# Where the value product stands among the argument blocks of a stick-breaking head

## What was changed

The value product moves from between argument blocks 2 and 3 to behind block 3; its helper function is written out in place. Instructions, operands, banks and waits stay as they are; only the order on TensorE is another.

```diff
--- before.py
+++ after.py
@@ -2504,20 +2504,6 @@
 STICK = (3, 2, 1, 0)
 
 
-def stick_out_pe(k, h, vb):
-
-    pe = k.nc.tensor
-    pe.wait_ge(*k.act_copied.at(4 * h + NT))
-    if h >= 1:
-        pe.wait_ge(*k.evacuated.at(h))
-    for q in range(NT):
-        for i in range(q + 1):
-            mm = pe.matmul(k.bank[7][:, q * HD:(q + 1) * HD],
-                           k.scr[4 * (h % 3) + i][:, (q - i) * P:(q - i + 1) * P],
-                           vb[:, i, h * HD:(h + 1) * HD], start=i == 0, stop=i == q)
-    mm.then_inc(*k.weighed.one())
-
-
 def stick_pe(k, padded, kb, vb, o):
     pe = k.nc.tensor
     for s in range(H + 2):
@@ -2533,10 +2519,8 @@
                 pe.matmul(k.bank[j][:, 0:S - j * P], kb[:, h // 2, j * P:(j + 1) * P], padded[:, h, j * P:S],
                           start=True, stop=True).then_inc(*k.scored.one())
         h = s - 1
-        for i in range(NT):
-            if i == NT - 1 and s >= 2:
-                stick_out_pe(k, s - 2, vb)
-            if 0 <= h < H:
+        if 0 <= h < H:
+            for i in range(NT):
                 n, m = S - i * P, 4 * h + i
                 bank = k.bank[4 + m % 3]
                 pe.wait_ge(*k.reduced.at(4 * h + NT))
@@ -2551,6 +2535,17 @@
                     mm = pe.matmul(bank[:, P:n], k.const("neg_before" if i else "neg_ones"),
                                    k.scr[4 * (h % 3) + i + 1][:, 0:n - P], start=False, stop=True)
                 mm.then_inc(*k.turned.one())
+        h = s - 2
+        if 0 <= h < H:
+            pe.wait_ge(*k.act_copied.at(4 * h + NT))
+            if h >= 1:
+                pe.wait_ge(*k.evacuated.at(h))
+            for q in range(NT):
+                for i in range(q + 1):
+                    mm = pe.matmul(k.bank[7][:, q * HD:(q + 1) * HD],
+                                   k.scr[4 * (h % 3) + i][:, (q - i) * P:(q - i + 1) * P],
+                                   vb[:, i, h * HD:(h + 1) * HD], start=i == 0, stop=i == q)
+            mm.then_inc(*k.weighed.one())
     pe.wait_ge(*k.evacuated.at(H))
     for i in range(NT):
         for j in range(4):
```

## The program it belongs to

```python
def stick_breaking_attention(q, k, v):
    B, H, T, dh = q.shape
    scale = dh ** -0.5
    outs = []
    for t0 in range(0, T, SB_Q_BLOCK):          # blocks of 128 queries
        t1 = t0 + SB_Q_BLOCK
        z = jnp.einsum('bhqd,bhkd->bhqk', q[:, :, t0:t1], k[:, :, :t1]).astype(jnp.float32) * scale
        causal = jnp.arange(t1)[None, :] < jnp.arange(t0, t1)[:, None]
        log_1m = jnp.where(causal, jax.nn.log_sigmoid(-z), 0.0)
        log_after = lax.cumsum(log_1m, axis=3, reverse=True) - log_1m
        w = jnp.where(causal, jnp.exp(jax.nn.log_sigmoid(z) + log_after), 0.0)
        outs.append(jnp.einsum('bhqk,bhkd->bhqd', w.astype(v.dtype), v[:, :, :t1]))
    return jnp.concatenate(outs, axis=2)
```

## Baseline

| what | us |
|---|---|
| median of 3 runs | 2846.81 (2845.99 to 2853.26) |
| the profiled execution's own time | 2845.99 |
| its span | 2844.7 |
| TensorE busy in the span | 2573.8 (90%) |
| VectorE busy | 1366.0 (48%) |
| ScalarE busy | 894.7 (31%) |
| first and last start of a score product (line 2533) | 1324.6, 1403.2 |
| first and last start of a value product (line 2515) | 1355.0, 1423.9 |

### Profiler output for the unedited kernel

The page is one execution under the profiler, slowest core; times in us unless marked ns, Lnnn a source line. Parts: engine busy times, 40 slices in busy tenths (PEclk is TensorE's granted clock), DMA queues, the critical chain, the costliest instruction groups (busy, mean ns, idle before and its releaser), DMA issues.

```text
span 2844.7 us, 33625 instructions
## 1 busy us (share of the span) xinstructions
PE 2573.8 (90%) x13257; PEld 2038.6 (72%) x13257; DVE 1366.0 (48%) x2313; ACT 894.7 (31%) x1616; POOL 441.0 (16%) x442
## 2 busy tenths in 40 slices
PE   6899989999599993998979999988988999899997
PEld 4798987667455552876768788766976976687876
DVE  7886755423311115327646675254745744433333
ACT  4344435322211112335633222234223222322222
POOL 4663513000122222200010000010300300100001
PEclk9899989999799996998989999999989989999998
DMA  5443412133499993320026565231011002232322
GB/s 188 133 147 105 126 36 71 42 89 85 174 385 418 418 389 126 97 67 1 1 74 187 173 210 155 67 83 44 1 38 52 1 23 77 79 96 79 107 82 67
DMA packets 315085, 340.86 MB, mean 120 GB/s; under 512 B 18801, under 2 KB 271857, under 8 KB 302513
## 3 DMA queue, kind: packets, MB, share of 16 engines
q1 hardware_dynamic: 292720, 281.79, 30.1%
q0 software_dynamic: 22208, 56.93, 5.7%
HBM read 372.21 MB, written 16.78 MB: 137 GB/s over the span
## 4 chain that ended last, share of the span: by engine, by line
PE 44%; DVE 3%; ACT 2%; issue 1%; ACTq 0%; DVEq 0%
PE bank L463 11%; PE bank L464 11%; PE bank L465 11%; PE bank L2952 5%; PE bank L3035 1%; PE bank L3022 1%; PE bank L3028 1%; PE bank L449 0%; DVE sb_w_lo L344 0%; DVE sb_scratch L548 0%; PE bank L450 0%; PE bank L451 0%; ACT sb_w_hi L338 0%; PE bank L3042 0%; PE bank L3236 0%
## 5 line engine op out<-in xcount | busy, mean ns | idle before, releaser
L344 DVE TENSOR_TENSOR sb_w_lo<-sb_weights,sb_w_hi 128x1024 fp32r<-128x1024 f32 (+2 forms) x221 | 247.2, 1127 | 487.0 <-ACT sb_w_hi L338 486.8
L463 PE MATMUL bank<-sb_h_hi,sb_w_hi 128*128 128x512 f32 x1040 | 420.7, 405 | 7.1 <-DVE sb_w_lo L344 7.1
L464 PE MATMUL bank<-sb_h_lo,sb_w_hi 128*128 128x512 f32 x1040 | 407.9, 392 | 0.0
L465 PE MATMUL bank<-sb_h_hi,sb_w_lo 128*128 128x512 f32 x1040 | 407.8, 392 | 0.0
L338 ACT CAST sb_w_hi<-sb_weights 128x1024 fp32r<-128x1024 f32 x224 | 215.4, 969 | 533.0 <-PE bank L465 469.8
L463 PEld LDWEIGHTS bank<-sb_h_hi,sb_w_hi 128*128 128x128 f32 x1040 | 196.8, 189 | 61.4 <-issue 21.2
L508 POOL TENSOR_TENSOR sb_scratch<-sb_scratch 128x512 f32<-128x512 f32 x30 | 38.6, 1285 | 1282.9 <-ACT sb_scratch L498 1282.9
L464 PEld LDWEIGHTS bank<-sb_h_lo,sb_w_hi 128*128 128x128 f32 x1040 | 197.0, 189 | 45.4 <-issue 5.3
L399 PE MATMUL bank<-sb_wide,sb_h_hi 128*128 128x512 f32 (+2 forms) x512 | 205.7, 402 | 24.3 <-DVE sb_h_lo L563 8.6
L465 PEld LDWEIGHTS bank<-sb_h_hi,sb_w_lo 128*128 128x128 f32 x1040 | 196.6, 189 | 42.4
L400 PE MATMUL bank<-sb_wide,sb_h_hi 128*128 128x512 f32 (+2 forms) x512 | 198.9, 389 | 0.0
(11 more groups left out here) (517 smaller groups left out, 4755.0 us busy)
## 6 DMA issues: line engine op xcount, KB each, us to landing
sb_weights<-ffn_w_in SPq DMA_DIRECT2D x88, 512.0 KB, 3.9
sb_weights<-w_in SPq DMA_DIRECT2D x52, 512.0 KB, 4.1
sb_xT<-ada_w POOLq DMA_DIRECT2D x24, 1024.0 KB, 6.7
sb_weights<-ada_w SPq DMA_DIRECT2D x24, 1024.0 KB, 5.3
sb_expert_weights<-w_down SPq DMA_DIRECT2D x22, 1024.0 KB, 9.6
sb_expert_weights<-w_gate SPq DMA_DIRECT2D x20, 1024.0 KB, 12.9
sb_expert_weights<-w_up SPq DMA_DIRECT2D x19, 1024.0 KB, 16.6
sb_weights<-ffn_w_out SPq DMA_DIRECT2D x32, 512.0 KB, 3.6
```

What stands on the lines that cost most here:

```text
L344: dve.tensor_tensor(u.lo[:, 0:u.kt, :], u.chunk.w, u.hi[:, 0:u.kt, :].bitcast(F32), ALU.subtract).then_inc(*k.lo.one())
L463: pe.matmul(bank[:], u.hi[:, kk, :], act[0][:, kk, :], start=first and kk == 0, stop=False)
L464: pe.matmul(bank[:], u.hi[:, kk, :], act[1][:, kk, :], start=False, stop=False)
L465: mm = pe.matmul(bank[:], u.lo[:, kk, :], act[0][:, kk, :], start=False, stop=last and kk == u.kt - 1)
```

## Timing with the edit

| kernel | median, us | runs |
|---|---|---|
| before | 2846.67 | 2835.93 to 2853.26, 5 runs |
| after the change | 2868.87 | 2864.19 to 2871.87, 5 runs |

The account below looks back on a forecast made before the run. TensorE was taken to bound the stick-breaking heads. A 1.65 us stall, 0.15 for release and weight load and 0.2 for the late copy made 2.0 us a head, 6 x 2.0 = +12.0 us: 2858.8 us, range 2852.5 to 2864.5.

Parts of the forecast that it names:

- the bank wait: Stick-breaking heads, steps 2 to 7: uncovered block 3 stalls TensorE 1.65 us until ScalarE's first exponential frees block 0's bank.
- ScalarE couldn't catch up: In the heads: ScalarE's chain of table loads, exponentials and logarithms starts from the scores, which the same stall delays.
- release and weight load: In front of block 3: an estimated 0.15 us for release and an uncovered weight load, added to the 1.65 us stall.
- the stall would reach the end of the kernel: Behind the heads: a meeting of the engines follows, so all of the +12.0 us should reach the end.
- The late copy of the value product on VectorE: After the next scores' start: copy ends at +0.62, where line 2597 started at +0.43; another 0.2 us on ScalarE's chain.
- the order matters only where it makes TensorE wait: In the stick-breaking heads: TensorE is busy for all of the 10.00 us, and no instruction is added or removed.
- TensorE's clock: In the heads: granted clock given as 1.00 (2.4 GHz); the sum has no term for a change of it.

## Looking back

### Why the prediction had the wait right and the sum too small

**The step that held: the bank wait.** The prediction said that block 3 would wait for the bank of block 0, which the value product had covered, and that ScalarE couldn't catch up, for 2.0 us a head on six heads, 12.0 us in all. With the new order TensorE waited 1.68 us in front of block 3, and a head with a whole clock took 12.81 us instead of 10.90, that is 1.91 us more; six of them are 11.5 us. In terms: 1.65 us until the bank was free and 0.15 for release and weight load had been forecast, 1.80 together; the idle time of 1.68 us was 1.54 until the bank was free and 0.14 from there to the matmul. When block 3 got a bank of its own and the new order was kept, the kernel took 0.9999 [0.9978, 1.0019] of the time before and the heads were back at 10.90 us. The main cause is therefore the wait for the shared bank, which the value product had covered: the whole loss of 19 to 22 us hangs on it, about half as the wait itself and about half as a lower clock of TensorE. The prediction also held that the stall would reach the end of the kernel; with the low clock's share taken out (half of the time at 1.2 GHz), the whole kernel was 8.9 us longer over six runs, and 10.0 us with unused products in the wait, so only 1 to 2 of the 11 us were absorbed behind the heads.

**A small term too large.** The late copy of the value product on VectorE was put at 0.2 us a head; VectorE's first pass moved by 0.11 us (from +0.43 to +0.54 us behind the scores' start). It counts only because the chain from the scores to the first exponential had become the limit: with a bank of its own for block 3 the copy was just as late, and a head took 10.90 us.

**The place as such.** The prediction said that the order matters only where it makes TensorE wait. With the value product one place further ahead than in the kernel before, the bank wait stayed covered, TensorE didn't wait at those six heads, and a head again took 10.90 us.

**The step that failed: TensorE's clock was left out of the sum.** The prediction took order to matter "only where it makes TensorE wait" and valued the wait at its own length, with TensorE at 1.00 throughout; what the idle time might do to the clock stood in the sum at nothing, without a reason. The time went up by 22 us, by 0.75% [0.53%, 0.96%], and on a second measurement of the same kernel by 0.66% [0.40%, 0.92%], about 19 us; 2868.87 us lay above the stated upper end of 2864.5. What the sum lacked is seen in the traces. From the third head's scores to the end of the heads, the kernel before took 77.64 us and the kernel after 95.40 us in one execution and 92.35 in another, 17.8 and 14.7 us more, of which the longer heads are 11.5. The remaining 6.3 and 3.2 us come with stretches of about 7 us each at a granted clock of 0.50 (1.2 GHz), two in the first execution and one in the second, in which a value product takes 3.73 us instead of 2.34 and the scores 4.35 instead of 2.32. The kernel before has none there. Half of the time at 0.50 in the two stretches is 6.8 and 4.1 us, about what is missing. Over all six runs of the second measurement, the low clock's share of the whole kernel (span times one minus the mean granted clock) was 189.2 us against 179.6 in 29 runs before: 9.6 us that the sum lacked, with a standard error of 2.6.

**Are the drops caused by the idle time?** Filling the wait with unused products, so that TensorE was busy while block 3 still started only when its bank was free, gave 12.75 us a head, a granted clock of 1.00 through all heads, 88.84 us for the same stretch (11.2 more than before: the wait alone), and 1.0039 [1.0022, 1.0057] of the time before, against 1.0066 [1.0040, 1.0092] for the same order unfilled. With a longer wait the filled kernel measured 1.0060 [1.0039, 1.0080] and the unfilled one 1.0079 [1.0056, 1.0101]. In both pairs more work took less time, by 5 to 9 us, though each pair's intervals overlap. Taken together they are clear of noise: the means differ by 6.7 and 8.3 us with standard errors of 3.0 and 2.9, 7.5 us together, with a 95% interval of about 3 to 12. All of it lies in the clock's share, which filling lowered by 7.8 and 9.0 us; the rest of the time stayed within about 1 us. Over all traces, the three in which TensorE idled for about 1.7 us or more at nearly every head had a drop among the heads, and the five in which it didn't (before, block 3 in its own bank, the product one place ahead, the two filled kernels) had none before the last value product. So it is shown that these idle times cost their length and some of the clock on top, and the pure wait is seen where it is filled: about 11 us. Which feature of them brings the clock down isn't shown, and a longer idle time brought no more drops.

**What stays open.** 11.5 us of longer heads and 3 to 6 us of clock inside them make 15 to 18 of the 19 to 22 us. By the averages over the runs the low clock costs about 9 us in all, so what the heads don't show is mostly low clock as well, outside the changed code. The traces can't say where: the same code behind the heads took 1414.1 to 1427.5 us from one kernel's profiled execution to the next, but 1340 to 1344 us in all eight with half of the time at 0.50 taken off. Its low-clock share was 85 us in two of the three traces with unfilled waits and 77 in the third, against 74 to 78 in the other five. Whether the changed heads bring further drops there, and how, wasn't shown.

### What to carry to other kernels

Before moving work on a full engine, ask what it stands in front of: a group that looks movable may be the cover for a wait on a buffer that comes free late, and the trace shows its slack as the distance from the releasing instruction's end to the covered one's start (here 1378.46 to 1378.99 us, 0.5 us of slack beside 2.18 us of cover). Once the cover is gone, either put it back somewhere ahead of the wait (here one place earlier did as well) or give the waiter its own buffer; both restored the time. And where TensorE has run at its full clock without a gap, price a new gap that comes at every turn of a loop above its length: here about 11 us of longer heads came with 3 to 6 us of slow clock among them and about 9 us in the whole kernel. When kernels differ by a few us, compare their time at either clock before looking for a cause in the code.

### What the runs showed of the hardware that was not expected

In a stretch where TensorE was otherwise always busy, idle times of 1.7 us, one in every 12.8 us, came with drops of the granted clock to 0.50 (1.2 GHz) for about 7 us, once or twice in six heads and at different heads in two executions of the same kernel. With unused matmuls in the gap it stayed at 1.00: seven products more at each of six heads, and the kernel came out 6 us faster by the medians (2860.94 against 2867.03 us).

The scatter between runs of one kernel is the clock's as well. Over 29 runs of the kernel before, the span went from 2837.5 to 2857.6 us, with a standard deviation of 5.6 us; span times mean granted clock had one of 2.0 us, part of which is the rounding of the clock to three digits.
